# Expert rows gathered by quarters and turned by VectorE in 32x32 blocks, in place of TensorE transposes

### What is the reference?

```python
def _moe(h, router_w, w_gate, w_up, w_down):
    probs = softmax(x @ router_w)                  # 16 experts in 4 groups of 4
    # each token picks one group and the top 2 experts inside it
    ...
    xb = x[buf_tok].reshape(nb, MOE_BLOCK, D)      # rows sorted by expert, padded
    def expert_block(args):
        xblk, e = args
        hid = silu(xblk @ w_gate[e]) * (xblk @ w_up[e])     # 1024 -> 512
        return hid @ w_down[e]                              # 512 -> 1024
    yb = map(expert_block, (xb, block_e))
    y  = zeros.at[buf_tok].add(yb * gate)          # back to the tokens
for layer in range(2):
    h = layer_norm(alpha * h + mixer(h))
    h = layer_norm(alpha * h + _moe(h, ...))
```

### Which lines change?

The list of slots is now kept by strip (40 columns of 32) and not by unit (10 columns of 128), and the table of token rows in HBM is seen as 2048 quarter rows of 256 features. For each unit GpSimd issues four indirect DMAs instead of one. Each fetches one strip of 32 slots: partition group r (32 partitions) receives quarter r of those 32 rows, so that a fetch is 128 pieces of 1 KB. VectorE then turns the unit in two instructions of 32x32 blocks straight into `xgT`, after the up product that read the former `xgT`; TensorE's eight transposes of each unit from 1 on and VectorE's copies from PSUM are gone. GpSimd may now fetch a unit when the rows that lay in its buffer (those of two units before) are turned; it waited for the unit just before until now. The selection work of VectorE in routing runs over 8x40 instead of 8x10 elements. Unit 0 and the extra blocks keep their way.

```diff
@@ -35,6 +35,8 @@
 STRIPS = [2, 2] + [3, 3, 2] * 4 + [2, 2]
 FIRST_STRIP = [sum(STRIPS[:p]) for p in range(NE)]
 NU = sum(STRIPS) * STRIP // P
+NS = NU * P // STRIP
+QUARTER = D // (P // STRIP)
 CAP, SMALL = 3 * STRIP, 2 * STRIP
 BY_RANK = [2] + [p for p in range(3, NE) if STRIPS[p] == 3] + [p for p in range(3, NE) if STRIPS[p] == 2] + [0, 1]
 WIDE = STRIPS.count(3)
@@ -119,7 +121,7 @@
         "c_iota": np.concatenate([
             np.tile(np.concatenate([np.arange(P), np.tri(EPG, k=-1).ravel(), favour,
                                     [STRIP * FIRST_STRIP[p] for p in BY_RANK]])[None, :], (P, 1)),
-            np.arange(T).reshape(NT, P).T], axis=1).astype(f),
+            D // QUARTER * np.arange(T).reshape(NT, P).T, j[:, None] // STRIP], axis=1).astype(f),
         "c_fold": (j[:, None] % STRIP == np.arange(NE)[None, :]).astype(f),
     }
 
@@ -145,8 +147,8 @@
         fold = sb("fold", [P, NE])
         prm = sb("prm", [P, NROWS])
         rot = sb("rot", [P, NT, 2, DKR // 2])
-        iota = sb("iota", [P, P + EPG * EPG + 2 * NE + NT])
-        row_at = sb("row_at", [P, NU], U32)
+        iota = sb("iota", [P, P + EPG * EPG + 2 * NE + NT + 1])
+        row_at = sb("row_at", [P, NS], U32)
         sm = sb("sm", [P, 512])
         dst = sb("dst", [P, NT, 2], U32)
         gts = sb("gts", [P, NT, 2])
@@ -252,7 +254,8 @@
         sig, gs, hid = (scratch[:, 512 * n:512 * n + 512] for n in range(3))
         hidT = scratch[:, 1536:2048].rearrange("p (n m) -> p n m", n=NF)
         first_rows = scratch[:, 3072:4096]
-        in_unit, past, token_of, lane = (scratch[:, 2048 + 80 * n:2128 + 80 * n] for n in range(4))
+        in_strip, past, token_of = (scratch[:, 2048 + 2 * NT * NS * n:2048 + 2 * NT * NS * (n + 1)] for n in range(3))
+        lane = scratch[:, 2048 + 6 * NT * NS:2048 + 6 * NT * NS + 2 * NT]
         yo = [scratch[:, 2048 + 1024 * n:3072 + 1024 * n] for n in range(2)]
         Yg = [[W3(20480, NT, D), W3(12288, NT, D)], [S3(8192, NT, D), S3(0, NT, D)]]
         y_last = xg[1]
@@ -263,6 +266,7 @@
 
         xs = nc.dram_tensor("slot_rows", [(NU + MAXX) * P, D], F32, kind="Internal").ap()
         token_rows = nc.dram_tensor("token_rows", [T, D], F32, kind="Internal").ap()
+        token_quarters = token_rows.rearrange("t (r n) -> (t r) n", n=QUARTER)
         rows = "(c p) n -> p c n"
 
 
@@ -743,11 +747,6 @@
                                                 block[:, half * 4 + c:D:ND], ident)
                         last.then_inc(xgT_ps[L], 1)
 
-                def turn_rows(u):
-
-                    pe.wait_ge(xg_in[u % 2], 16 * (L * (NU // 2 - 1 + u % 2) + (u + 1) // 2))
-                    turn(xg[u % 2])
-
                 def turned_extra_rows(j):
 
                     pe.wait_ge(extra_sel[L], j * 3 + 3)
@@ -762,7 +761,7 @@
 
                     pe.wait_ge(sel_done, (L + 1) * (NT + 1))
                     for k in range(2 * NT):
-                        last = pe.matmul(ps[:, 7, 0:NU], lane_sel[:, k, :], token_of[:, k * NU:(k + 1) * NU],
+                        last = pe.matmul(ps[:, 7, 0:NS], lane_sel[:, k, :], token_of[:, k * NS:(k + 1) * NS],
                                          start=(k == 0), stop=(k == 2 * NT - 1))
                     last.then_inc(cum_ps, 1)
 
@@ -853,7 +852,6 @@
                     if u == 0:
                         pe.wait_ge(slots_done, 2 * L + 1)
                     up(u)
-                    turn_rows(u + 1)
                     if u > 0:
                         down(u - 1)
                     turn_hidden(u)
@@ -1886,24 +1884,27 @@
                 v.tensor_copy(tbl[0:1, T_ORDER:T_ORDER + NE], r_ord[0:1]).then_inc(table_done, 1)
 
                 def by_choice(a):
-                    return view(a, 0, [[NU, 2 * NT], [1, NU]])
-
-                slot_of_choice = view(r_first, 0, [[1, 2 * NT], [0, NU]])
-                done(v.scalar_tensor_tensor(by_choice(past), view(iota[:], 0, [[0, 2 * NT], [1, NU]]), -float(P),
+                    return view(a, 0, [[NS, 2 * NT], [1, NS]])
+
+                slot_of_choice = view(r_first, 0, [[1, 2 * NT], [0, NS]])
+                done(v.scalar_tensor_tensor(by_choice(past), view(iota[:], 0, [[0, 2 * NT], [1, NS]]), -float(STRIP),
                                             slot_of_choice, ALU.mult, ALU.add))
-                done(v.tensor_scalar(in_unit, past, 0.0, None, ALU.is_ge))
-                done(v.scalar_tensor_tensor(in_unit, past, float(P), in_unit, ALU.is_lt, ALU.mult))
-                done(v.tensor_tensor(past, past, in_unit, ALU.mult))
-                done(v.tensor_reduce(lane[:, 0:2 * NT], by_choice(past), AX.X, ALU.add))
-                v.tensor_tensor(lane_sel, view(iota[:], 0, [[0, 2 * NT], [1, P]]),
-                                view(lane, 0, [[1, 2 * NT], [0, P]]), ALU.is_equal)
-                v.tensor_tensor(view(token_of, 0, [[NT * NU, 2], [NU, NT], [1, NU]]),
-                                view(in_unit, 0, [[NT * NU, 2], [NU, NT], [1, NU]]),
-                                view(iota[:], P + EPG * EPG + 2 * NE, [[0, 2], [1, NT], [0, NU]]), ALU.mult
+                done(v.tensor_scalar(in_strip, past, 0.0, None, ALU.is_ge))
+                done(v.scalar_tensor_tensor(in_strip, past, float(STRIP), in_strip, ALU.is_lt, ALU.mult))
+                done(v.tensor_tensor(past, past, in_strip, ALU.mult))
+                done(v.tensor_reduce(lane, by_choice(past), AX.X, ALU.add))
+                v.tensor_tensor(view(lane_sel, 0, [[P, 2 * NT], [STRIP, P // STRIP], [1, STRIP]]),
+                                view(iota[:], 0, [[0, 2 * NT], [0, P // STRIP], [1, STRIP]]),
+                                view(lane, 0, [[1, 2 * NT], [0, P // STRIP], [0, STRIP]]), ALU.is_equal)
+                v.tensor_tensor(view(token_of, 0, [[NT * NS, 2], [NS, NT], [1, NS]]),
+                                view(in_strip, 0, [[NT * NS, 2], [NS, NT], [1, NS]]),
+                                view(iota[:], P + EPG * EPG + 2 * NE, [[0, 2], [1, NT], [0, NS]]), ALU.mult
                                 ).then_inc(sel_done, 1)
                 v.tensor_scalar(col("xrel"), r_first, -float(NU * P), None, ALU.add)
                 dve.wait_ge(cum_ps, 2 * L + 2)
-                v.tensor_copy(row_at[:], ps[:, 7, 0:NU]).then_inc(slots_done, 1)
+                quarter_at = P + EPG * EPG + 2 * NE + NT
+                v.tensor_scalar(row_at[:], ps[:, 7, 0:NS], iota[:, quarter_at:quarter_at + 1], None, ALU.add
+                                ).then_inc(slots_done, 1)
                 for k, (d, slot) in enumerate(slots):
                     done(v.tensor_tensor(by_token(r_rk), by_token(d), per_token(slot), ALU.is_equal))
                     done(v.tensor_tensor(r_rk, r_rk, r_x, ALU.mult))
@@ -1950,9 +1951,18 @@
 
             def moe(L):
 
-                def copy_rows(b):
+                def turn_rows(u):
+
+                    dve.wait_ge(xg_in[u % 2], 16 * 4 * (L * (NU // 2 - 1 + u % 2) + (u + 1) // 2))
+                    dve.wait_ge(up_mm[L], u)
                     for half in range(2):
-                        dve.wait_ge(xgT_ps[L], b * 2 + half + 1)
+                        v.transpose(xgT[:, half * 4:half * 4 + 4, :],
+                                    view(xg[u % 2], half * 4, [[1, ND // 2], [QUARTER, P // STRIP], [ND, STRIP]])
+                                    ).then_inc(xgT_done[L], 1)
+
+                def copy_extra_rows(j):
+                    for half in range(2):
+                        dve.wait_ge(xgT_ps[L], (j + 1) * 2 + half + 1)
                         v.tensor_copy(xgT[:, half * 4:half * 4 + 4, :],
                                       ps[:, 4 + half, :].rearrange("p (c n) -> p c n", c=4)).then_inc(xgT_done[L], 1)
 
@@ -1983,12 +1993,12 @@
                     v.tensor_copy(hidT, ps[:, 6, :].rearrange("p (c n) -> p c n", c=NF)).then_inc(hidT_done[L], 1)
 
                 hidden(0, first=True)
-                copy_rows(1)
+                turn_rows(1)
                 copy_hidden(0)
                 for u in range(1, NU):
                     hidden(u)
                     if u + 1 < NU:
-                        copy_rows(u + 1)
+                        turn_rows(u + 1)
                     copy_hidden(u)
                     if u == 1:
                         last_gates(L)
@@ -2005,7 +2015,7 @@
                         with dve.Fori(0, PER_ROUND, 1) as i:
                             j = r * PER_ROUND + i
                             build_extra_sel(j)
-                            copy_rows(j + NU)
+                            copy_extra_rows(j)
                             hidden(j + NU)
                             copy_hidden(j + NU)
 
@@ -2135,16 +2145,18 @@
             def moe(L):
 
                 def gather_rows(u):
-                    pool.indirect_dma_start(xg[u % 2], None, token_rows,
-                                            bass.IndirectOffsetOnAxis(ap=row_at[:, u:u + 1], axis=0)
-                                            ).then_inc(xg_in[u % 2], 16)
```

(7 more changed lines are left out.)

### What did one profiled run look like?

One profiled execution on the slowest core, in us unless ns is written; L12 is line 12 of the kernel. 1 busy time (PEld: TensorE's weight loads), 2 busy tenths in 40 slices (PEclk: granted clock), 3 DMA queues, 4 the chain that ended last, 5 costly groups with the idle time before them and its releaser, 6 DMA issues.

```text
span 1246.1 us, 14131 instructions
## 1 busy us (share of the span) xinstructions
PE 1201.1 (96%) x5555; PEld 575.6 (46%) x5555; DVE 548.5 (44%) x1066; ACT 213.7 (17%) x336; POOL 173.2 (14%) x132
## 2 busy tenths in 40 slices
PE   8999999899999998899999999999899899999987
PEld 4784474443333333444555555555454433333332
DVE  1885881763111112700655575557625723111107
ACT  0018300210000001112122212221112100000002
POOL 0002100003000002000222232223300022000013
PEclk9999999999999999999999999999999899999998
DMA  9900096399999999343222012200055899999994
GB/s 343 362 1 0 30 393 248 141 346 402 425 428 427 426 427 391 131 117 135 68 68 68 15 54 68 67 0 1 0 218 221 325 400 414 427 427 427 428 423 170
DMA packets 78547, 294.74 MB, mean 237 GB/s; under 512 B 6580, under 2 KB 46360, under 8 KB 65688
## 3 DMA queue, kind: packets, MB, share of 16 engines
q1 hardware_dynamic: 67904, 266.22, 54.3%
q0 software_dynamic: 4896, 17.83, 3.6%
q10 hardware_dynamic: 5688, 9.85, 2.1%
HBM read 271.34 MB, written 22.54 MB: 236 GB/s over the span
## 4 chain that ended last, share of the span: by engine, by line
PE 84%; DVE 7%; DMA 6%; issue 1%; ACT 0%; SPq 0%; DVEq 0%
PE ps L788 20%; PE ps L969 15%; PE ps L825 9%; PE ps L694 8%; PE ps L577 4%; PE ps L991 4%; PE ps L574 4%; PE ps L956 4%; DMA W<-moe_w_down 3%; DMA S<-moe_w_down 3%; PE ps L1021 2%; PE ps L562 2%; PE ps L742 2%; PE ps L845 1%; PE ps L665 1%; DVE S L2042 1%
## 5 line engine op out<-in xcount | busy, mean ns | idle before, releaser
L788 PE MATMUL ps<-W,S 128*64 128x512 f32 (+1 forms) x1200 | 272.7, 593 | 2.0 <-DMA W<-moe_w_up 0.9
L969 PE MATMUL ps<-hT,W 128*128 128x512 f32 x512 | 232.5, 593 | 0.7 <-ACT W L1099 0.7
L788 PEld LDWEIGHTS ps<-W,S 128*64 128x64 f32 (+1 forms) x1200 | 81.6, 123 | 132.6 <-issue 130.7
L788 PE MATMUL ps<-S 128*32 128x512 f32 (+1 forms) x592 | 140.4, 593 | 0.0
L969 PEld LDWEIGHTS ps<-hT,W 128*128 128x128 f32 x512 | 92.8, 191 | 90.4 <-issue 88.5
L825 PE MATMUL ps<-W,hT 128*64 128x512 f32 (+1 forms) x512 | 114.6, 600 | 5.5 <-DMA W<-moe_w_down 2.3
L2180 POOL TENSOR_TENSOR W<-S,sq 128x256 f32<-128x256 f32 x64 | 73.5, 1148 | 159.3 <-PE ps L991 115.5
L1099 ACT ACTIVATE hT<-ps 128x512 f32<-128x512 f32 x68 | 39.1, 597 | 319.1 <-PE ps L825 235.4
L2138 POOL DMA_INDIRECT S<-token_rows,row_at x18 | 17.4, 968 | 505.3 <-PE ps L742 287.1
L825 PE MATMUL ps<-S,hT 128*32 128x512 f32 (+1 forms) x384 | 84.9, 594 | 1.0 <-DVE hT L1983 1.0
L2084 DVE TENSOR_TENSOR S<-S 128x512 f32<-128x512 f32 x64 | 47.8, 747 | 68.2 <-PE ps L991 56.3
(11 more groups left out here) (309 smaller groups left out, 1401.0 us busy)
## 6 DMA issues: line engine op xcount, KB each, us to landing
W<-moe_w_gate SPq DMA_DIRECT2D x22, 2048.0 KB, 17.1
W<-moe_w_up SPq DMA_DIRECT2D x20, 2048.0 KB, 17.1
W<-moe_w_down SPq DMA_DIRECT2D x20, 2048.0 KB, 22.0
S<-moe_w_down SPq DMA_DIRECT2D x12, 2048.0 KB, 22.3
S<-moe_w_up SPq DMA_DIRECT2D x10, 2048.0 KB, 18.9
S<-moe_w_gate SPq DMA_DIRECT2D x8, 2048.0 KB, 17.5
W<-w_in_odd SPq DMA_DIRECT2D x32, 512.0 KB, 6.5
slot_rows<-hT ACTq DMA_DIRECT2D x18, 512.0 KB, 10.7
```

What stands on the lines that cost most here:

```text
L788: last = pe.matmul(ps[a:a + n, bank, :], xgT[:, c, a:a + n], home(kind, p)[:, c, :], start=(c == 0), stop=(c == ND - 1))
L969: last = pe.matmul(ps[:, f % 2, :], ring[slot][:, f, c, :], hT[:, c, :], start=(c == 0), stop=(c == ND - 1))
```

### How long did it take before?

| | before |
|---|---|
| median of 3 runs | 1251.62 us (1248.41 to 1252.68) |
| span of the profiled execution | 1246.1 us |
| PE busy | 1201.1 us (96%) |
| DVE busy | 548.5 us (44%) |
| POOL busy | 173.2 us (14%) |
| chain that ended last | PE 84%, DVE 7%, DMA 6%, issue 1% |
| HBM read / written | 271.34 MB / 22.54 MB |

### What happened to the run time?

The edit cost 0.61% of the run time.

| | before | after |
|---|---|---|
| median of 5 runs | 1251.62 us (1248.41 to 1255.25) | 1259.19 us (1256.89 to 1261.03) |
| span of the profiled execution | 1246.1 us | 1255.7 us |
| PE busy | 1201.1 us | 1191.8 us |
| DVE busy | 548.5 us | 559.7 us |
| POOL busy | 173.2 us | 225.7 us |

The ratio is 1.0061, with a 95% interval of 1.0044 to 1.0077: the changed kernel is 7.6 us slower. TensorE has less to do and the kernel takes longer.

A forecast was written before the change was run, and what follows sets the result against it. The prediction took the weight stream, level with TensorE, to bound the MoE stages: plus 5.5 us of costs less 2 us of filled holes, about 3.5 us per layer, 7 us in all, gave 1258 us, range 1245 to 1268.

The forecast's parts named there:

- the stream and not TensorE sets the end: MoE stages: DMA engines full at 428 GB/s mid-stage, so almost none of TensorE's about 20 us lies on the deciding path.
- the filled holes: Start of each MoE stage, where the weight stream is not full: 2 us per layer come back, at most 3 us.
- the four fetches of unit 1: Each layer's first fetch becomes four issues, rows land some 4 us later, TensorE stands about 3 us, 1 to 2 us lost.
- the holes in the stream: Start of each MoE stage: the share of the weight stream not full, 6% of 45 us, where TensorE would stand.
- the pieces of 1 KB: Token-row fetches in smaller pieces: may cost about 1 us more of DMA time per layer.
- the eight fetches back: End of each MoE stage: they start earlier and share the stream with the last weights, about 2 us per layer.
- TensorE's wait of 2.30 us for the last down weights: Layer 1's end of stage: TensorE already waits 2.30 us for these weights, and this wait only grows.
- the fall of the clock under the last down product: Granted clock, already 0.68 there, falls further after a longer wait, under a product of 8.49 us: about 1 us per layer.
- the 7 us that the prediction gave: Whole kernel slower by 7 us in all, about 3.5 us per layer.
- the size of the saving: Eight transposes less per unit, 1.09 us, about 20 us of TensorE's time; at most 3 us per layer can come back.
- its four costs: Per layer: unit 1's late rows, 1 KB pieces, fetches back sharing the stream, lower clock under the last down product; 5.5 us.
- the late rows of unit 1: Start of each MoE stage: rows land some 4 us later through four issues, about 1 to 2 us lost per layer.

### Why the step to four fetches outweighed what TensorE saved

The main cause, outright: the MoE stages are bound by the stream of weights, so TensorE's saving was worth 4.9 us (VectorE's turn alone, with whole-row fetches, ratio 0.9961); with every refill of a weight buffer cut to half its bytes the same edit gave 16.5 us. The whole change ended 7.6 us above the kernel before, so the rest of it, four fetches per unit and the list by strips, cost 12.5 us. Held against the trace of the turn alone, the profiled execution of the changed kernel is 8.7 us longer. The stream of weights takes 1.1 us more in layer 0, where unit 1's rows come late, and 3.7 us more in layer 1, where the longer list comes late. From the last landing to VectorE's last instruction it takes 0.7 us more. Another 3.1 us pass at the very end, when only GpSimd's closing drain (the DRAIN instruction at the end of its queue) is still running, 9.67 us long instead of 5.26 with 88 indirect DMAs instead of 34.

Point by point:

- That the stream and not TensorE sets the end was the prediction's ground, and it held: in the changed kernel the stream moved 429 GB/s in the middle of the stage while TensorE was busy for 34.85 of 40 us. Much of the 1.09 us of transposes per unit became waits for weights: with VectorE's turn alone TensorE waited 10.5 us for the up weights, against 0.9 us in the kernel before.
- It let the filled holes return about 2 us per layer. The turn alone returned 4.9 us in two layers, so this was sized about right.
- It had TensorE stand about 3 us for the four fetches of unit 1 and lose 1 to 2 us of it per layer. With four fetches for unit 1 alone this term was too small: TensorE stood 6.6 us in two layers, and 10.8 us were lost, 5.4 us per layer. The estimate had counted the holes in the stream. The trace of that run shows TensorE standing 3.46 us in layer 1, then matmuls of 1.07 instead of 0.60 us at a lower clock, and the refills behind them were issued 4.2 and 4.8 us later than with the turn alone, counted from the layer's first refill. In the changed kernel itself, whose pieces landed sooner, TensorE stood 2.1 us in layer 0 and the refill was 1.9 us late, which is near the predicted size. In layer 1 unit 1's rows delayed nothing. So 10.8 us is an upper bound there.
- It gave the pieces of 1 KB about 1 us per layer. Four fetches in the other eight units of each layer cost about 3.4 us in two layers, but 3.1 us of that pass at the end of the program, in GpSimd's closing drain, so little is left for the pieces. The Trainium skill, "DMA: Bandwidth & Descriptors", section Specifications, gives 512 B as the least transfer for line rate, which a piece of 1 KB exceeds. The trace agrees as far as it goes: for the same 17.83 MB the software queue takes 3.8% of the DMA engines in the changed kernel and 3.8% with the turn alone and its rows of 4 KB (3.6% in the kernel before). It does not show the pieces one by one, as the 9216 of them lie in fewer packets. The changed kernel, then the turn alone:

```profile
q0 software_dynamic: 5760, 17.83, 3.8%
```

```profile
q0 software_dynamic: 4896, 17.83, 3.8%
```

- It had the eight fetches back start earlier and compete with the last weights, 2 us per layer. This did not happen: they started 4.5 and 7.5 us later (484.42 and 1215.98 us), of which 2.2 and 3.3 us were there at the layer's first refill already. Even with the turn alone they started 0.8 us later in layer 0 and only 0.4 us earlier in layer 1, counted from the first refill. In layer 1 of the changed kernel they cost by being late: the merges behind them ended at 1234.8 us and became part of the chain, and from the last landing to VectorE's last instruction the kernel took 28.4 us instead of 27.2.
- It had TensorE's wait of 2.30 us for the last down weights only grow, and put the fall of the clock under the last down product at 1 us per layer. The wait was 2.06 us, and the product took 0.3 us more (8.78 against 8.49 us). The clock fell elsewhere: after the wait in unit 7 (0.68 for a stretch, 9.17 us in layer 0 and 8.64 us in layer 1 for products of about 7 us), as it also did in layer 0 with the turn alone (9.62 us), and in layer 1 behind VectorE's longer list of slots (0.66, 11.36 us instead of 9.66).
- That longer list was no term of the sum. In layer 1 TensorE waited 0.60 us for it and then ran slowly, and unit 1's rows were no longer what came last there. The refill behind unit 0 went out 5.7 us later than before, where the first one had been 3.3 us later: 2.4 us lost there.
- GpSimd's closing drain was no term either. It kept the end of the program waiting for about 3.1 us, and it took the same 9.67 us in all three kernels with four fetches for every unit.

So the total came out near the 7 us that the prediction gave, but in part by luck: the stream as the bound and the size of the saving were right, while of its four costs only the late rows of unit 1 showed near their size, and in one layer. The longer list and the closing drain, which it did not name, made up for the others. What stays open is how the 12.5 us between the turn alone and the whole change divide exactly. The parts above are read from one execution of each kernel, which differ by 8.7 us; no run had the right pieces with the list made faster, nor four fetches for unit 1 without those of unit 2 right behind them. The run with four fetches everywhere and the short list came out slower (1262.45 us) than the changed kernel with the long one (1259.19 us), though the intervals of their ratios overlap. Its pieces landed later; that this is the whole reason is not shown.

### What carries over to other kernels?

Before an engine is relieved, look at whether its waits are short because it is the bound or because two bounds run level: here TensorE waited almost nowhere, and yet 11.6 of the 16.5 us that it could save were lost to a DMA stream at 428 GB/s. Count what a transfer split in four costs where it is needed first and nothing runs ahead of it; in later rounds, with a buffer in advance, the same split was nearly free. Look at the end of the program too: 54 more fetches made GpSimd's queue the last to finish, by 3.1 us. Halving the suspected bound's load, in both kernels, told in one comparison what the saving would be worth without it (16.5 us against 4.9).

### What did the runs show of the hardware?

VectorE's turn of 128x512 float32 in 32x32 blocks was dearer than the copy that it replaced (all 36 of them, ns min/median/max, of the changed kernel and of the kernel before):

```profile
L1959 DVE STREAM_TRANSPOSE S<-S x36: 1068/1092/1116, 281.0 to 1189.6; 128x512 f32<-128x512 f32 x36
```

```profile
L1956 DVE COPY S<-ps x36: 679/682/684, 276.9 to 1181.4; 128x512 f32<-128x512 f32 x36
```

It reads with a stride here, and no run tells the stride's share. The Trainium skill, "VectorE: DVE Perf Modes", section The three transpose paths, has VectorE at 311 ns and TensorE at 390 ns for 128x128 of bf16. For float32 in this kernel it is the other way round: four such blocks, turned in tiles of 32x32, took VectorE 1092 ns, and eight transposes took 1.09 us of TensorE's chain, that is about 273 against 136 ns for each block.

With four fetches for unit 1 alone, a single stop of TensorE of 3.46 us in layer 1 was followed by about 3.4 us of matmuls that came 0.85 us apart instead of 0.43 (1.07 instead of 0.60 us each), that is at the lower of the clock's two levels, 1.2 of 2.4 GHz (granted clock 0.51 from 1016.46 to 1019.86 us). The 128 matmuls took 15.59 us in the chain instead of 13.9, so the stop cost half as much again as its own length.

GpSimd's closing drain grew with the number of indirect DMAs that the program had issued: 5.26 us after 34 (the kernel before, the turn alone), 5.76 us after 40 (four fetches for unit 1 alone), 9.67 us after 88 (the changed kernel). That is, as an estimate from these figures, 0.08 us for each. In the kernel before the drain ended over 1 us ahead of SyncE's queue and so cost nothing.
